# Value pages issued by GpSimd, X awaited by eighths, and the causal mask added by a matmul

## The edit

Values are issued by GpSimd, between and behind its stores; SyncE keeps keys and weights. The norm weights come ahead of X, and each chunk of X has a semaphore of its own. VectorE waits for the tables later in a layer. The retention output does the four products with VT of a chunk, and then the four with the state SS. The causal mask is added to the scores by a product of the identity with the mask, in place of four VectorE additions a head.

```diff
--- before.py
+++ after.py
@@ -250,2 +250,3 @@
         tables_in, pars_in, x_in, pt_in = sem("tables_in"), sem("pars_in"), sem("x_in"), sem("pt_in")
+        chunk_in = [sem(f"chunk_in{k}") for k in range(KD)]
         small_in, sd_in = sem("small_in"), sem("sd_in")
@@ -304,3 +305,3 @@
 
-        plain = lambda e: e.wait_ge(x_in, 16 * (KD + 1))
+        plain = lambda e: e.wait_ge(x_in, 16)
 
@@ -322,5 +323,5 @@
                 sp.sem_inc(s, CREDIT)
-            for k in range(KD):
-                sp.dma_start(X[:, k, :], xd[k]).then_inc(x_in, 16)
             sp.dma_start(NW[:, :], nwd).then_inc(x_in, 16)
+            for k in range(KD):
+                sp.dma_start(X[:, k, :], xd[k]).then_inc(chunk_in[k], 16)
             sp.wait_ge(pt_clamped, 1)
@@ -339,3 +340,3 @@
 
-            def four_pages(l, at, what, s, half):
+            def four_keys(l, at, s, half):
 
@@ -347,10 +348,6 @@
                     bb, j = (4 * half + i) // PAIR, (4 * half + i) % PAIR
-                    if what == "keys":
-                        sp.dma_start(KT[:, s, bb, j * P:(j + 1) * P],
-                                     katd[bass.ds(row, 1), :, :].rearrange("a p n -> p (a n)")).then_inc(keys_in[s], 16)
-                        sp.dma_start(RT[32 * bb:32 * bb + 32, s, j * P:(j + 1) * P],
-                                     karp[bass.ds(row, 1), :, :].rearrange("a p n -> p (a n)")).then_inc(keys_in[s], 16)
-                    else:
-                        sp.dma_start(VA[:, s, bb, j * P:(j + 1) * P],
-                                     kav[bass.ds(row, 1), :, :].rearrange("a p n -> p (a n)")).then_inc(values_in[s], 16)
+                    sp.dma_start(KT[:, s, bb, j * P:(j + 1) * P],
+                                 katd[bass.ds(row, 1), :, :].rearrange("a p n -> p (a n)")).then_inc(keys_in[s], 16)
+                    sp.dma_start(RT[32 * bb:32 * bb + 32, s, j * P:(j + 1) * P],
+                                 karp[bass.ds(row, 1), :, :].rearrange("a p n -> p (a n)")).then_inc(keys_in[s], 16)
 
@@ -358,7 +355,3 @@
                 for half in range(2):
-                    four_pages(l, k * (GB_ * PAIR), "keys", s, half)
-
-            def values(l, k, s):
-                for half in range(2):
-                    four_pages(l, k * (GB_ * PAIR), "values", s, half)
+                    four_keys(l, k * (GB_ * PAIR), s, half)
 
@@ -368,6 +361,2 @@
 
-            def values_free(l, k):
-                sp.wait_ge(values_used, l * NSTEP + k + 1)
-                settle(sp)
-
             with sp.Fori(0, DEPTH) as l:
@@ -382,16 +371,8 @@
                     g = u - (NRAW + 1)
-                    if g < 8:
-                        four_pages(l, (g // 2 % 2) * (GB_ * PAIR), ("keys", "values")[g // 4], g // 2 % 2, g % 2)
-                for k in range(2):
-                    keys_free(l, k)
-                    keys(l, k + 2, k)
-                with sp.Fori(0, (NSTEP - 4) // 2) as it:
+                    if g < 4:
+                        four_keys(l, (g // 2) * (GB_ * PAIR), g // 2, g % 2)
+                with sp.Fori(0, (NSTEP - 2) // 2) as it:
                     for j in range(2):
-                        keys_free(l, it * 2 + (j + 2))
-                        keys(l, it * 2 + (j + 4), j)
-                        values_free(l, it * 2 + j)
-                        values(l, it * 2 + (j + 2), j)
-                for k in range(NSTEP - 2, NSTEP):
-                    values_free(l, k - 2)
-                    values(l, k, k % 2)
+                        keys_free(l, it * 2 + j)
+                        keys(l, it * 2 + (j + 2), j)
                 wait_full(sp, l, "dy")
@@ -414,5 +395,23 @@
         def _(pool):
-            pool.wait_ge(x_in, 16 * (KD + 1))
+            for k in range(KD):
+                pool.wait_ge(chunk_in[k], 16)
             pool.dma_start(C[:, :], constd).then_inc(tables_in, 16)
             pool.sem_inc(layers_saved, CREDIT)
+            pool.wait_ge(pt_clamped, 1)
+
+            def values(l, k, s):
+                for half in range(2):
+                    _, numbers = nc.values_load_multi_w_load_instructions(
+                        PT_SB[0:1, bass.ds(k * (GB_ * PAIR) + 4 * half, 4)], engines=[mybir.EngineType.Pool], min_val=0,
+                        max_val=N_PHYS - 1, skip_runtime_bounds_check_because="Vector has clamped the page numbers to the pool")
+                    for i, page in enumerate(numbers):
+                        row = l * N_PHYS + page
+                        bb, j = (4 * half + i) // PAIR, (4 * half + i) % PAIR
+                        pool.dma_start(VA[:, s, bb, j * P:(j + 1) * P],
+                                       kav[bass.ds(row, 1), :, :].rearrange("a p n -> p (a n)")).then_inc(values_in[s], 16)
+
+            def values_free(l, k):
+                pool.wait_ge(values_used, l * NSTEP + k + 1)
+                settle(pool)
+
             with pool.Fori(0, DEPTH) as l:
@@ -435,4 +434,6 @@
                 pool.dma_start(sl(lat_o), Z[:, Z_CKV, :]).then_inc(saved, 16)
+                values(l, 0, 0)
                 wait(pool, "kr_roped", l, 1)
                 pool.dma_start(sl(rope_o), Z[0:32, Z_KR, :]).then_inc(saved, 16)
+                values(l, 1, 1)
                 wait_emptied(pool, l, "in10")
@@ -447,2 +448,4 @@
                 pool.dma_start(sl(pret_o), SS[:, 3, :]).then_inc(saved, 16)
+                values_free(l, 0)
+                values(l, 2, 0)
                 wait_emptied(pool, l, "du")
@@ -450,2 +453,8 @@
                 pool.dma_start(sret_o[bass.ds(l, 1)].rearrange("a p k n -> p (a k) n"), SD[:, :, :]).then_inc(saved, 16)
+                values_free(l, 1)
+                values(l, 3, 1)
+                with pool.Fori(0, (NSTEP - 4) // 2) as it:
+                    for j in range(2):
+                        values_free(l, it * 2 + (j + 2))
+                        values(l, it * 2 + (j + 4), j)
                 wait(pool, "fout_ready", l, NJ)
@@ -531,5 +540,6 @@
 
-            act.wait_ge(x_in, 16 * (KD + 1))
+            act.wait_ge(x_in, 16)
             for k in range(KD - 1):
-                chunk(None, 0, k, next_weight(None, k), lambda: None)
+                chunk(None, 0, k, next_weight(None, k), lambda: act.wait_ge(chunk_in[k], 16))
+            act.wait_ge(chunk_in[KD - 1], 16)
             with act.Fori(0, DEPTH) as l:
@@ -856,3 +866,3 @@
             dve.sem_inc(S["hl_ready"][0], 1 + CREDIT)
-            dve.wait_ge(x_in, 16 * (KD + 1))
+            dve.wait_ge(x_in, 16)
             for k in range(KD - 1):
@@ -862,3 +872,2 @@
                 links[0] = 0
-                dve.wait_ge(tables_in, 16)
                 lo(l, 0)
@@ -979,2 +988,3 @@
 
+                dve.wait_ge(tables_in, 16)
                 rope(l, "pkr", Z[0:32, Z_KR, :], slice(0, 32), "cosm", "sinm", ("xl_ready", KD), "kr_roped")
@@ -1134,7 +1144,2 @@
                                 wait_full(dve, l, n)
-                            dg = ps(n)[:, q % 2, 128 * q:128 * q + 128]
-                            i = V_.tensor_tensor(dg, dg, const("causal"), ALU.add)
-                        link(i)
-                        for q in range(4):
-                            n = f"s{'AB'[q // 2]}{h}"
                             i = V_.tensor_reduce(STAT[:, 4 + q:5 + q], ps(n)[:, q % 2, 0:128 * (q + 1)], AX, ALU.max)
@@ -1500,2 +1505,3 @@
                 tile(l, "ro")
+                ro = lambda n, h: ps("ro")[half(h), h // 2, P * n:P * n + P]
                 for n in range(4):
@@ -1503,8 +1509,7 @@
                         o = 256 * (h % 2) + P * (h // 2)
-                        out = ps("ro")[half(h), h // 2, P * n:P * n + P]
-                        last = mm(out, VT[:, n, HD * h:HD * h + HD], SM[:, n, o:o + P], start=True, stop=(n == 0))
-                        if n:
-                            c = h // 2
-                            last = mm(out, SS[half(h), n - 1, HD * c:HD * c + HD], QD[half(h), c, P * n:P * n + P],
-                                      start=False, stop=True)
+                        last = mm(ro(n, h), VT[:, n, HD * h:HD * h + HD], SM[:, n, o:o + P], start=True, stop=(n == 0))
+                    for h in range(RH * (n > 0)):
+                        c = h // 2
+                        last = mm(ro(n, h), SS[half(h), n - 1, HD * c:HD * c + HD], QD[half(h), c, P * n:P * n + P],
+                                  start=False, stop=True)
                 last.then_inc(full("ro"), 1)
@@ -1581,4 +1586,5 @@
                                 tile(l, n)
-                            last = mm(ps(n)[:, q % 2, 0:P * (q + 1)], QCs[s][:, h % 2, P * q:P * q + P],
-                                      KCs[s][:, h % 2, 0:P * (q + 1)], start=True, stop=True)
+                            mm(ps(n)[:, q % 2, 0:P * (q + 1)], QCs[s][:, h % 2, P * q:P * q + P],
+                               KCs[s][:, h % 2, 0:P * (q + 1)], start=True, stop=False)
```

(7 more changed lines are left out.)

## The program it belongs to

```python
def retention_chunk(q, k, v, S0, log_gamma):
    ...
    s = jnp.einsum('blhd,bmhd->bhlm', q, k) * decay
    inner = jnp.einsum('bhlm,bmhe->blhe', s, v)
    cross = jnp.einsum('blhd,bhde->blhe', q, S0) * jnp.exp(log_gamma[None, :] * (idx[:, None] + 1.0))[None, :, :, None]
    ...
    return inner + cross, S

def mla_attend_causal(q_lat, q_rope, ckv, k_rope):
    ...
        s = (jnp.einsum('bqhr,bkr->bhqk', ql, ckv) + jnp.einsum('bqhd,bkd->bhqk', qr, k_rope)).astype(jnp.float32)
        qpos = start + jnp.arange(MLA_Q_BLOCK)
        s = jnp.where(kpos[None, :] <= qpos[:, None], s, NEG_INF)
        p = jax.nn.softmax(s, axis=-1).astype(ckv.dtype)
        return jnp.einsum('bhqk,bkr->bqhr', p, ckv)
    ...

def mla_attend_paged(q_lat, q_rope, ckv, k_rope, pool_lat, pool_rope, page_table):
    DB, T, H, R = q_lat.shape
    past_lat = pool_lat[page_table].reshape(DB, -1, R)
    past_rope = pool_rope[page_table].reshape(DB, -1, MLA_ROPE)
    s_past = jnp.einsum('bqhr,bkr->bhqk', q_lat, past_lat) + jnp.einsum('bqhd,bkd->bhqk', q_rope, past_rope)
    ...
    return jnp.einsum('bhqk,bkr->bqhr', p_past, past_lat) + jnp.einsum('bhqk,bkr->bqhr', p_new, ckv)
```

## Where the time went without the edit

| what | value |
|---|---|
| time, median of 3 runs | 1709.8 us (1707.3 to 1714.24) |
| the profiled execution | 1712.13 us, span 1710.5 us |
| TensorE matmul busy | 1438.8 us (84%) |
| VectorE, ScalarE busy | 901.9 us (53%), 546.3 us (32%) |
| GpSimd busy | 24.6 us (1%) |
| mean share of DMA time, SyncE's queue | 24.7% of 16 engines |
| mean granted TensorE clock | 0.903 |
| chain that ended last | PE 59%, SyncE's issuing 13%, issue 6%, DVE 5%, ACT 2%, DMA 1% |
| SyncE's lines in it | L349 (KT) 4%, L354 (VA) 4%, L351 (RT) 4%, L342 (page numbers) 2% |

### Its profile

The page is one execution under the profiler, slowest core; times in us unless marked ns, Lnnn a source line. Parts: engine busy times, 40 slices in busy tenths (PEclk is TensorE's granted clock), DMA queues, the critical chain, the costliest instruction groups (busy, mean ns, idle before and its releaser), DMA issues.

```text
span 1710.5 us, 31164 instructions
## 1 busy us (share of the span) xinstructions
PE 1438.8 (84%) x10850; PEld 1269.8 (74%) x10850; DVE 901.9 (53%) x1540; ACT 546.3 (32%) x854; POOL 24.6 (1%) x49
## 2 busy tenths in 40 slices
PE   4987866457999999999999876654699999999993
PEld 4985422225999999999999743322398999999993
DVE  5586343324476653666656834423436666346664
ACT  3341132213344422333423313311224443223341
POOL 1000000000000000000010000000000000000001
PEclk9997687678999999999999977877799999999997
DMA  7311222221222223222352022222122322232221
GB/s 273 113 56 31 61 79 79 78 79 50 88 80 86 84 84 107 86 98 72 104 185 86 23 73 64 77 78 76 37 101 73 98 87 76 95 111 86 70 93 50
DMA packets 119421, 146.66 MB, mean 86 GB/s; under 512 B 16609, under 2 KB 90626, under 8 KB 119202
## 3 DMA queue, kind: packets, MB, share of 16 engines
q1 hardware_dynamic: 116114, 133.54, 24.7%
q0 software_dynamic: 3216, 11.97, 1.9%
HBM read 141.20 MB, written 4.45 MB: 85 GB/s over the span
## 4 chain that ended last, share of the span: by engine, by line
PE 59%; SPq 13%; issue 6%; DVE 5%; ACT 2%; DMA 1%; DVEq 0%; ACTq 0%; POOL 0%
PE PS L1315 53%; SPq L349 4%; SPq L354 4%; SPq L351 4%; SPq L342 2%; PE PS L1617 1%; DVE RS L838 1%; PE PS L1459 1%; PE PS L1582 1%; DVE STAT L1140 0%; PE PS L1568 0%; PE PS L1330 0%; DMA out_y<-XF 0%; DVE R L915 0%; DVE XNL L832 0%
## 5 line engine op out<-in xcount | busy, mean ns | idle before, releaser
L1315 PE MATMUL PS<-XNH,WH 128*128 128x260 f32 x2176 | 446.4, 287 | 45.2 <-DVE WL L812 30.2
L1315 PE MATMUL PS<-XNH,WL 128*128 128x260 f32 x2176 | 443.3, 286 | 0.0
L1315 PE MATMUL PS<-XNL,WH 128*128 128x260 f32 x2176 | 442.7, 285 | 0.0
L1315 PEld LDWEIGHTS PS<-XNH,WH 128*128 128x128 f32 x2176 | 340.0, 190 | 49.4 <-issue 37.2
L478 ACT ACTIVATE WH<-RAW 128x1024 fp32r<-128x1024 f32 x200 | 211.5, 1057 | 439.3 <-PE PS L1315 361.4
L1315 PEld LDWEIGHTS PS<-XNH,WL 128*128 128x128 f32 x2176 | 339.2, 190 | 0.3
L1315 PEld LDWEIGHTS PS<-XNL,WH 128*128 128x128 f32 x2176 | 338.5, 190 | 0.3
L812 DVE TENSOR_TENSOR WL<-RAW,WH 128x1024 fp32r<-128x1024 f32 x200 | 244.4, 1222 | 169.2 <-ACT WH L478 164.0
L1315 PE MATMUL PS<-HL,WH 128*128 128x260 f32 x704 | 141.9, 283 | 0.0
L1315 PE MATMUL PS<-HH,WL 128*128 128x260 f32 x704 | 141.6, 282 | 0.0
L1315 PE MATMUL PS<-HH,WH 128*128 128x260 f32 x704 | 141.2, 282 | 0.0
(11 more groups left out here) (243 smaller groups left out, 1479.2 us busy)
## 6 DMA issues: line engine op xcount, KB each, us to landing
RAW<-in_units SPq DMA_DIRECT2D x134, 512.0 KB, 3.3
KT<-in_kat SPq DMA_DIRECT2D x256, 64.0 KB, 1.8
VA<-in_ka SPq DMA_DIRECT2D x256, 64.0 KB, 1.8
RAW<-in_units SPq DMA_DIRECT2D x32, 384.0 KB, 3.1
RAW<-in_units SPq DMA_DIRECT2D x32, 320.0 KB, 2.8
RT<-in_kar SPq DMA_DIRECT2D x256, 16.0 KB, 1.7
C<-in_const POOLq DMA_DIRECT2D x1, 2196.0 KB, 10.0
X<-in_x SPq DMA_DIRECT2D x8, 260.0 KB, 3.7
```

Of the source, the lines that this page charges most:

```text
L1315: last = mm(PS[i % 4][0:rows, hb, 0:HB], w, x(kk)[:, hb * HB:(hb + 1) * HB], start=(kk == 0 and s == 0), stop=(kk == total - 1 and s == 2))
```

## On the chip

Faster: a run takes 5.8% less time than it did.

The kernel takes 1614.7 us (median of 4 runs, 1610.9 to 1615.8) where the kernel before, run beside it, takes 1712.0 us: a ratio of 0.942 (95% interval 0.937 to 0.947), 97 us less.

A forecast was written before the change was run, and what follows sets the result against it. The prediction took SyncE's queue issuing, not an engine, to bound the paged attention. Gains of 72 (values on GpSimd), 3 (start) and 1 us (retention output) sum to 76 us, so 1634 us, range 1612 to 1664.

The forecast's parts named there:

- Main cause: Paged attention: SyncE's issuing is the bound; values on GpSimd save about 36 us a layer, 72 us in all.
- The step time left: Paged attention decode steps: SyncE keeps 9.4 us of key issues a step, where the period was 15.0 us.
- GpSimd as issuer: Paged attention: GpSimd needs 0.54 us an issue, about 5 us for eight value pages, hidden beside SyncE.
- The other side of the forecast: Paged attention: GpSimd needs over 2 us a page, steps become 2 us longer, about 1750 us; chance of slower 0.04.
- the small terms: Outside the paged attention: 3 us from X by eighths, about zero from the mask, 1 us at most from retention output.
- The order of the retention output: Retention output: reordering its products gives 1 us at most.
- The start: Kernel start: with X taken by eighths, the first product should start about 3 us earlier.
- The mask: Attention heads: four short TensorE products a head replace two 0.50 us VectorE pieces, about zero together.

The follow-up runs named there:

- the eighths: Kernel before with only norm weights ahead of X, X waited for by eighths and tables waited for later: 1708.1 us against 1712.8, ratio 0.997.

## Afterwards

### Why the forecast held, and what it mis-sized

The forecast was 1634 us, 1612 to 1664, from a gain of 76 us; the kernel takes 1614.7 us, 97 us less than before. The direction, the main cause and the range were right; the sum was 21 us short, and the time lies near the lower edge of the range. Part of the nearness is luck: the gain from the retention output was 12 us larger than forecast, and a loss of 5.6 us at the end, which was not in the sum, took some of it back; without it the kernel would have taken about 1609 us (1614.7 less 5.6, an estimate), below the range.

- **Main cause, right: SyncE's issuing was the bound of the paged attention.** In the kernel before it issued 24 copies a decode step in 15.0 us, one behind the other. With the value pages alone moved to GpSimd the kernel takes 1638.3 us against 1712.9, 75 us off, where 72 had been forecast for this term. Heads 2 to 6 fall from 113.8 to 78.3 us in layer 0 and from 114.4 to 78.7 us in layer 1. That it was the issues and not the bytes was shown by one copy of two pages in place of two copies: same bytes, four issues fewer a step, and 25 us off. There 36 had been expected: SyncE's period fell to 13.5 us and not to 12.2. GpSimd's copies also go in fewer packets (90747 in the whole kernel instead of 119421, for the same 147 MB), but the paired copies had 117374 and gained all the same, and the DMA engines, busy for 28% of heads 2 to 6 in the kernel before, were busy for 37% with the values on GpSimd, so they were not at their limit. The Trainium skill says in "DMA: Bandwidth & Descriptors", under "Issuing engines are not separate DMA queues", that issuing from several engines only saves the sequencer's time, "which is usually small relative to the DMA itself". Both halves agree with one copy of this case (a 64 KB copy of keys lands 1.8 us after its issue in the kernel before, and the next issue follows 0.52 us behind), but three or four are in flight, and it is the 15.0 us of 24 issues that a step waits for.
- **The step time left, right.** About 9.4 us a step had been forecast from SyncE's key issues; six steps take 54.1 us, 9.0 each. TensorE now waits 33.5 us for key pages and no longer 99.2 us for value pages, so the same queue is still a part of the bound, at a shorter period.
- **GpSimd as issuer, right where it was used.** 0.54 us an issue had been read from its stores, and its 256 value issues take 0.542 us each. The other side of the forecast, over 2 us a page, did not come; its sum was loose too, as 2 us more in each of 26 steps are 52 us, which with the 4 us of the small terms taken off gives 1758 and not 1750. A value page lands 2.3 us after its issue against 1.9 us for a key page of SyncE. The Trainium skill gives about 1 us to the first byte for GpSimd's path and 0.6 us for SyncE's ("DMA: Bandwidth & Descriptors", "Specifications"); the 0.4 us between the two medians agree with that.
- **The order of the retention output, mis-sized: this is the step that failed.** The forecast gave it 1 us at most, without a row for it. Alone it takes the kernel from 1712.9 to 1699.8 us, 13 us. In the kernel before, the products with 128 rows and those with 64 rows alternated, and 28 of them took 15.7 us in layer 0 (165.88 to 181.54), at a granted clock of 0.50, and 10.3 us in layer 1 (1001.90 to 1012.15). By kind they take about 5 us. In a run with the kinds alternating but no two neighbours in one PSUM region, the kernel after loses 10 us (1624.7 against 1614.7), so it is the alternation and not the wait for the product just before that costs: 0.36 us a product against 0.15, both at a granted clock of 1.00. The Trainium skill has the rule in "TensorEngine Tiling (Array Packing)", "Key Properties": changing the tiling mode drains TensorE. The trace agrees in direction; how much is the drain and how much lost overlap of neighbours stays open.
- **Why 13 us and not 10.** In each layer the stretch with these products is about 30 us when they alternate and 25 when they don't, which gives 10. But with alternating kinds it was 34.6 to 35.8 us in 4 of 12 profiled layers, at a granted clock of 0.50 in all four (in one profile 29.8 us at 0.67 in layer 0 and 35.6 us at 0.50 in layer 1), and 24.7 to 25.1 us in all 4 profiled layers with the order by kind. If a third of all layers go that way, the mean is 3 to 4 us more, an estimate from these counts that would make 13 to 14; it is argued and not shown. Why the clock stays at the lower level in some executions isn't settled.
- **The start, a little more than forecast.** 3 us had been put down for it; the first product starts 4.65 us earlier (22.23 to 17.58), and alone the eighths measured 4.7 us less, which their interval doesn't tell from zero. Layer 0's input stage behind it was 125.7 us long instead of 128.7 after the change, but that is no gain of moving the values: a kernel that has them on GpSimd too took 127.9 us, and TensorE's busy time makes the difference (115.1 against 117.8 us), not its waits.
- **The mask, right as far as can be told.** Zero had been forecast. From head 6 to head 7, where no page is waited for, the kernel before takes 13.2 us and the kernel after 11.4, but the granted clock was 0.87 there and then 1.00; at 0.87 the head takes 13.1 us with the mask's products. Whether those products help the clock to stay up isn't shown. Alone the mask is worth 3 us by the medians, which the interval doesn't tell from zero.
- **A loss that was not forecast.** GpSimd's DRAIN at the end of the program takes 9.30 us instead of 3.75, 5.6 us on the path to the end. It is 9.30 us with the value pages alone on GpSimd too, and 3.75 us in the profiles of every kernel that leaves them on SyncE.

The four parts alone measured 74.6, 13.1, 3.0 and 4.7 us less, 95.4 in sum, and together 97: they act mostly in different stretches. The last two are each inside their noise, so this closeness proves little.

### What to carry to other kernels

When a stage copies many small pieces, count issues by queue and multiply by the period between them, not by the time that one issue is shown to take (0.52 us against 0.33 here), and add the gaps in which the page numbers are read (24 issues make 12.5 of the 15.0 us of a step, the gaps the rest); if that is longer than the engines' work, another issuing engine with little to do is worth more than any change to the arithmetic. Then look at what TensorE runs in a row: here products of different row counts that took turns cost more than twice as much each as in groups of one kind (0.36 us against 0.15), and the busy share didn't show it. And before a shorter stretch is put down to a change, compare the granted clock in both: 1.8 us a head looked like the mask's, and at the same clock they were gone.

### What the runs showed of the hardware

- TensorE's busy share of the retention stretch is nearly the same in both orders, 87% of 30.2 us and 85% of 25.0 us in layer 1; the distance from start to start tells them apart.
- GpSimd's closing DRAIN was 3.75 us with 49 instructions on GpSimd and 9.30 us with 306, of which 256 issue value pages. Two points only; what in them it grows with wasn't tried.
- SyncE's issue is 0.33 us busy but 0.52 us apart, and once in a while takes 0.9 to 1.5 us, in the kernel before as well as with paired copies.
- With its 256 value pages of 64 KB on GpSimd the kernel moved the same bytes in 36864 packets fewer on the hardware queue and 8192 more on the software queue: 144 packets a page from SyncE, 32 from GpSimd.
- From head 6 to head 7, with the mask's products in both, it was 11.4 us at a granted clock of 1.00 and 13.1 us at 0.87.
